# Wider matmuls in the 32-row triangular inverse and a 128-row state update, in a hybrid encoder step on eight cores

### What does this kernel compute?

```python
def step(S, inp):
    r_t, w_t, k_t, v_t, kk_t, a_t = inp
    sa = einsum('bhij,bhj->bhi', S, -kk_t)
    S = S * w_t[:, :, None, :] + sa[..., None] * (kk_t * a_t)[:, :, None, :] + v_t[..., None] * k_t[:, :, None, :]
    return S, einsum('bhij,bhj->bhi', S, r_t)
S_T, o = lax.scan(step, S0, (rh, wh, kh, vh, kk, ah))   # over all frames
```

### Which lines change?

In the inverse, `packed_twice` multiplies one 32 x 32 block by a pair of blocks that lie side by side (the power of X and the sum P), 64 columns wide; the doubling goes from six `packed_product`s (x2, p2, y4, p3, t, p4) in five hops to l1 and l4 with 32 columns and l2 and l3 with 64. The later steps move up by one hop, and one filling slot moves from 6.6 to 1.15. In the chain, k and b of a chunk are transposed into one tile `kb` (k in one half of the partitions, b in the other), and v and `sa` lie in one tile `vs` in the same way, so that the update of the state is one matmul of 128 rows per head in place of two of 64 that add up. For that, `sa` is produced in the other partition half (`side`, `slot`), heads 4 to 7 of `as` and `sa` swap halves, and the matmuls of `as` go in another order. On DVE `vb`, `y4` and `y8` are new, `p4` is `t16`, and `ra` is one operation in place of two of 64 partitions. On ACT `y4` and `t` become `x4`, `xv` is one copy in place of three, and `sa` one in place of two. The outputs of the own frames read v and `sa` through 128 rows too.

```diff
-FILL = ((0.4, 2.4, 3.6, 4.6, 5.8, 6.6, 7.6, 8.6, 9.5), (0.4, 2.4, 3.6, 4.6, 5.8, 6.6, 7.6, 8.6, 9.5))
+FILL = ((0.4, 1.15, 2.4, 3.6, 4.6, 5.8, 7.6, 8.6, 9.5), (0.4, 1.15, 2.4, 3.6, 4.6, 5.8, 7.6, 8.6, 9.5))
...
+def side(c, h):
+
+    return c ^ h // 4
+
+
 def slot(c, h):
 
-    j, par = divmod(h, 2)
-    return j + 4 * (par ^ c)
-
-
-def packed(c, s):
-
-    return s % 4 + 4 * (s // 4 ^ c)
+    return 4 * (h % 2) + 2 * c + h // 2 % 2
+
...
-I_T = Steps({p: ["u", "lk", "tk", "tv", "tb", "x2", "p2", "y4", "p3", "t", "p4", "nt", "z", "ud", "w", "e"]
-             + ["br", "kr"] * full(p) for p in PAIRS})
-I_V = Steps({p: ["x1", "uo", "lk", "y1", "y2", "p2", "p3", "p4", "dt", "z", "zt", "w", "e"] + ["br", "kr"] * full(p) for p in PAIRS})
-I_A = Steps({p: ["kt", "vt", "bt", "x2", "y4", "t", "nt", "ud1", "ud3", "w", "e"] for p in PAIRS})
+I_T = Steps({p: ["u", "lk", "kb0", "tv", "kb1", "l1", "l2", "l3", "l4", "nt", "z", "ud", "w", "e"]
+             + ["kr"] * full(p) for p in PAIRS})
+I_V = Steps({p: ["x1", "uo", "lk", "y1", "vb", "y2", "y4", "p2", "y8", "p3", "t16", "dt", "z", "zt", "w", "e"]
+             + ["lr"] * full(p) for p in PAIRS})
+I_A = Steps({p: ["kb0", "va", "kb1", "x2", "x4", "nt", "ud1", "ud3", "w", "e"] for p in PAIRS})
 I_G = Steps({p: ["p1", "t0", "t1"] for p in PAIRS})
 C_T = Steps({p: ["xv"] + each(p, "as", "sa", "up") for p in PAIRS})
 C_A = Steps({p: ["xv"] + each(p, "sa") for p in PAIRS})
...
-C_V = Steps({p: each(p, "ra", "rb", "s1", "s2") for p in PAIRS})
+C_V = Steps({p: each(p, "ra", "s1", "s2") for p in PAIRS})
 OWNED = range(PRE_PAIRS, NPAIRS)
...
+        s1, s2 = (place(f"pair{i}", [128, 2, 8, 32], at_i + 4096 + 2048 * i) for i in range(2))
...
+        kb = [[new(f"kb{i}{c}", [128, 8, CH]) for c in range(2)] for i in range(2)]
+        vs = [new(f"vs{i}", [128, 16, CH]) for i in range(2)] + [place("vs2", [128, 16, CH], at_rw + 12288)]
...
+            def packed_twice(b, lhs, pair):
+                out = PS[:, b, :].rearrange("p (s h w) -> p s h w", s=2, w=32)
+                for h in range(8):
+                    for q in (0, 2, 1, 3):
+                        mm = pe.matmul(out[quarter(q), :, h, :], lhs[quarter(q), h, :], pair[quarter(q), :, h, :], start=True, stop=True)
+                return mm
...
+                    step("kb0")
+                    turned(b5, lambda j: bk[p % 2][:, j, 0:128]).then_inc(iT, 1)
...
-                    pe.wait_ge(iA, I_A.at(p, "vt"))
-                    pe.wait_ge(iV, I_V.at(p, "y1"))
-                    step("x2")
+                    pe.wait_ge(iA, I_A.at(p, "va"))
+                    pe.wait_ge(iV, I_V.at(p, "vb"))
+                    step("l1")
                     packed_product(b3, qb, qa).then_inc(iT, 1)
                     yield it(p, 3.0)
-                    pe.wait_ge(iA, I_A.at(p, "bt"))
+                    pe.wait_ge(iA, I_A.at(p, "x2"))
                     pe.wait_ge(iV, I_V.at(p, "y2"))
                     pe.wait_ge(iG, I_G.at(p, "p1"))
-                    step("p2")
-                    packed_product(b4, qf, qd).then_inc(iT, 1)
-                    pe.wait_ge(iA, I_A.at(p, "x2"))
+                    step("l2")
+                    packed_twice(b4, qf, s1).then_inc(iT, 1)
+                    yield it(p, 4.0)
+                    pe.wait_ge(iA, I_A.at(p, "x4"))
+                    pe.wait_ge(iV, I_V.at(p, "p2"))
                     if p + 1 < NPAIRS:
                         pe.wait_ge(eA, E_A.at(p + 1, "a3"))
-                    step("y4")
-                    packed_product(b5, qe, qf).then_inc(iT, 1)
-                    yield it(p, 4.0)
-                    pe.wait_ge(iA, I_A.at(p, "y4"))
-                    pe.wait_ge(iV, I_V.at(p, "p2"))
-                    step("p3")
-                    packed_product(b3, qa, qb).then_inc(iT, 1)
+                    step("l3")
+                    packed_twice(b5, qb, s2).then_inc(iT, 1)
                     yield it(p, 5.0)
                     pe.wait_ge(iV, I_V.at(p, "p3"))
-                    step("t")
-                    packed_product(b4, qa, qd).then_inc(iT, 1)
+                    step("l4")
+                    packed_product(b3, qf, s1[:, 1]).then_inc(iT, 1)
                     yield it(p, 6.0)
-                    pe.wait_ge(iA, I_A.at(p, "t"))
-                    step("p4")
-                    packed_product(b5, qa, qe).then_inc(iT, 1)
-                    yield it(p, 7.0)
                     pe.wait_ge(iV, I_V.at(p, "dt"))
                     step("nt")
-                    packed_product(b3, qc, qb).then_inc(iT, 1)
-                    yield it(p, 8.0)
...
-                    for h in (0, 4, 2, 6, 1, 5, 3, 7):
+                    for h in (0, 4, 1, 5, 2, 6, 3, 7):
                         for c in (0, 1):
-                            s = slot(c, h)
-                            mm = pe.matmul(crossed(c, s), lk[i][half(c), s, :], v_[half(c), h, :], start=True, stop=True)
+                            at = CH * (slot(0, h) // 4 * 2 + slot(0, h) % 4)
+                            mm = pe.matmul(PS[half(side(c, h)), (B_RHS, B_UP)[c], at:at + CH], lk[i][half(c), past(h), :],
+                                           vs_[half(c), stacked(c, h), :], start=True, stop=True)
                     mm.then_inc(cT, 1)
                     for c in chunks(p):
-                        at0 = 0.45 * c
                         yield ct(p, (1.3, 5.5)[c])
                         if p == SAMPLE:
                             pe.wait_ge(st_ld, 16)
...
                             pe.wait_ge(cA, C_A.at(p, "xv"))
                         now = st_read(p, c)
                         step(f"as{c}")
-                        for j in range(4):
-                            for par in range(2):
-                                out = PS[half(c), (B_RHS, B_UP)[par ^ c], CH * j:CH * j + CH]
+                        for n in range(2):
+                            for h in (2 * n, 2 * n + 5, 2 * n + 4, 2 * n + 1):
+                                j, par = divmod(h, 2)
+                                out = PS[half(side(c, h)), (B_RHS, B_UP)[par], CH * n:CH * n + CH]
                                 mm = pe.matmul(out, at_[i][half(par), j, CH * c:CH * c + CH], now[half(par), j, :], start=True, stop=True)
                         mm.then_inc(cT, 1)
                         yield ct(p, (2.6, 6.5)[c])
-                        pe.wait_ge(cV, C_V.at(p, f"rb{c}"))
+                        pe.wait_ge(cV, C_V.at(p, f"ra{c}"))
                         pe.wait_ge(iV, I_V.at(p, "e"))
                         pe.wait_ge(iA, I_A.at(p, "e"))
                         pe.wait_ge(iG, I_G.at(p, "t1"))
                         step(f"sa{c}")
-                        for s in (0, 4, 1, 5, 2, 6, 3, 7):
-                            mm = pe.matmul(crossed(c, s), tt[i][half(c), packed(c, s), :], rhs[half(c), s, :], start=True, stop=True)
+                        for n in range(4):
+                            for h in (n, n + 4):
+                                r, s = side(c, h), slot(c, h)
+                                mm = pe.matmul(PS[half(1 - c), (B_RHS, B_UP)[h // 4], CH * n:CH * n + CH], tt[i][half(r), s, :],
+                                               rhs[half(r), s, :], start=True, stop=True)
                         mm.then_inc(cT, 1)
                         yield ct(p, (4.3, 8.3)[c])
                         pe.wait_ge(cA, C_A.at(p, f"sa{c}"))
                         step(f"up{c}")
                         for h in range(8):
                             j, par = divmod(h, 2)
-                            out = PS[half(par), B_UP, 256 + CH * j:256 + CH * j + CH]
-                            pe.matmul(out, ktok[i][half(c), h, :], v_[half(c), h, :], start=True, stop=False)
-                            mm = pe.matmul(out, btok[i][half(c), h, :], s_[half(c), slot(c, h), :], start=False, stop=True)
+                            mm = pe.matmul(PS[half(par), B_UP, 256 + CH * j:256 + CH * j + CH], kb[i][c][:, h, :], vs_[:, stacked(c, h), :],
+                                           start=True, stop=True)
...
+                    yield it(p, 1.3)
+                    dve.wait_ge(iT, I_T.at(p, "tv"))
+                    step("vb")
+                    dve.tensor_copy(vs_of(p)[half(1), 8:16].rearrange("p a w -> p (a w)"), PS[half(1), b3, :]).then_inc(iV, 1)
                     yield it(p, 2.35)
-                    dve.wait_ge(iT, I_T.at(p, "x2"))
+                    dve.wait_ge(iT, I_T.at(p, "l1"))
                     turn("y2", qf, PS[:, b3, 0:256])
-                    yield it(p, 3.4)
-                    dve.wait_ge(iG, I_G.at(p, "p1"))
-                    grow("p2", qb, qd, b4, "p2")
-                    yield it(p, 4.4)
+                    yield it(p, 3.35)
+                    dve.wait_ge(iA, I_A.at(p, "x4"))
+                    turn("y4", qb, PS[:, b4, 0:256])
+                    grow("p2", s2[:, 1], s1[:, 1], b4, "l2", 256)
+                    yield it(p, 4.35)
```

(137 more changed lines are left out.)

82 lines of the change are left out of this document (39 added, 43 removed).

### What does the profiler show before the change?

How to read it: one execution, slowest core, us unless ns; L and a number is a source line. 1 busy time by engine, 2 the same in 40 slices (tenths; PEclk the granted TensorE clock), 3 DMA queues, 4 the chain that set the end, 5 groups by cost and what they waited for, 6 DMA issues and landing times.

```text
span 1028.8 us, 43716 instructions; the slowest of 8 cores (1024.9 to 1028.8 us)
## 1 busy us (share of the span) xinstructions
PE 937.1 (91%) x20101; PEld 859.1 (84%) x20101; DVE 619.3 (60%) x1128; ACT 540.2 (53%) x1018; POOL 256.7 (25%) x248
## 2 busy tenths in 40 slices
PE   1989999999998998988999988988899999999996
PEld 1878888888887887877879876877789899999996
DVE  5574657655664574475556655555457967777533
ACT  5654655566546555555546545554345655555441
POOL 0221131213121311321112221310000336555441
PEclk9999999999999999998989998999799999999998
DMA  8210101001001001012223322011125746556561
GB/s 263 52 44 3 45 4 44 6 4 46 3 4 46 3 11 54 4 47 64 85 67 101 104 59 65 25 68 44 44 75 174 251 141 193 186 182 181 174 184 57
DMA packets 30901, 82.47 MB, mean 80 GB/s; under 512 B 3584, under 2 KB 13696, under 8 KB 30592
## 3 DMA queue, kind: packets, MB, share of 16 engines
q1 hardware_dynamic: 30720, 79.70, 25.2%
HBM read 77.98 MB, written 1.80 MB: 78 GB/s over the span
## 4 chain that ended last, share of the span: by engine, by line
PE 69%; DVE 13%; ACT 10%; issue 5%; DMA 2%; POOL 0%; DVEq 0%; SPq 0%; ACTq 0%
PE PS L805 42%; PE PS L828 7%; ACT L1077 2%; PE PS L861 2%; DMA xr<-xpre 2%; PE PS L867 2%; ACT wh L1100 2%; PE PS L1022 1%; PE PS L839 1%; ACT ktl L1183 1%; DVE sq L1500 1%; PE PS L1014 1%; DVE xr L1489 1%; PE PS L1005 1%; PE PS L819 1%
## 5 line engine op out<-in xcount | busy, mean ns | idle before, releaser
L1100 ACT ACTIVATE wh<-raw 128x1024 fp32r<-128x1024 f32 (+1 forms) x120 | 125.2, 1044 | 123.2 <-PE PS L805 116.9
L805 PE MATMUL PS<-hh,pw_hi 128*128 128x260 f32 x504 | 159.2, 316 | 9.1 <-DVE hl L1510 6.1
L1486 DVE TENSOR_TENSOR wl<-raw,wh 128x1024 fp32r<-128x1024 f32 (+1 forms) x86 | 106.4, 1239 | 69.0 <-ACT wh L1100 68.2
L805 PE MATMUL PS<-hl,pw_hi 128*128 128x260 f32 x504 | 144.8, 287 | 1.0 <-issue 1.0
L805 PE MATMUL PS<-hh,pw_lo 128*128 128x260 f32 x504 | 144.6, 287 | 0.0
L828 PEld LDWEIGHTS PS<-pack,pack 32*32 32x32 f32 x8704 | 90.7, 107 | 40.5 <-issue 14.0
L828 PE MATMUL PS<-pack,pack 32*32 32x32 f32 x8704 | 105.5, 196 | 19.4 <-issue 6.1
L1448 POOL TENSOR_SCALAR tt<-pack,parity 128x256 f32<-128x256 f32 x34 | 33.1, 984 | 317.6 <-DVE pack L1714 317.6
L805 PEld LDWEIGHTS PS<-hh,pw_hi 128*128 128x128 f32 x504 | 97.2, 193 | 18.0 <-issue 9.7
L805 PE MATMUL PS<-h2h,wh 128*128 128x260 f32 x352 | 99.5, 283 | 2.2 <-DVE h2l L1629 2.2
L805 PEld LDWEIGHTS PS<-hl,pw_hi 128*128 128x128 f32 x504 | 97.2, 193 | 4.1 <-issue 4.0
(11 more groups left out here) (258 smaller groups left out, 2337.4 us busy)
## 6 DMA issues: line engine op xcount, KB each, us to landing
raw<-w SPq DMA_DIRECT2D x96, 512.0 KB, 3.9
raw<-w_down SPq DMA_DIRECT2D x16, 512.0 KB, 4.1
xr<-xpre SPq DMA_DIRECT2D x7, 1040.0 KB, 7.0
pw_raw<-w SPq DMA_DIRECT2D x9, 512.0 KB, 14.1
raw<-w_down SPq DMA_DIRECT2D x8, 384.0 KB, 3.9
xff<-xfull SPq DMA_DIRECT2D x1, 1424.0 KB, 6.1
xres<-xfull SPq DMA_DIRECT2D x1, 1040.0 KB, 9.0
y<-xres SPq DMA_DIRECT2D x8, 130.0 KB, 2.0
```

What stands on the lines that cost most here:

```text
L805: mm = pe.matmul(PS[:, b, 0:n], wt, mov[:, kk_, c0:c0 + n], start=starts and a == 0, stop=stops and a == 2)
L1100: act.activation(wh[i][:, 0:n], raw[raw_buf[u]][:, 0:n], ACT.Copy).then_inc(hi_done, 1)
L1486: dve.tensor_tensor(wl[i][:, 0:n], raw[raw_buf[u]][:, 0:n], wh[i][:, 0:n], ALU.subtract).then_inc(lo_done["V"], 1)
```

### How long did it take before?

| | before |
|---|---|
| median of the timed runs | 1039.88 us |
| profiled execution's own time | 1030.55 us |
| its span, slowest core | 1028.8 us |
| PE / PEld busy | 937.1 us (91%) / 859.1 us (84%) |
| DVE / ACT / POOL busy | 619.3 us (60%) / 540.2 us (53%) / 256.7 us (25%) |
| chain that ended last | PE 69%, DVE 13%, ACT 10%, issue 5%, DMA 2% |

### Faster or slower?

New time over old: 0.9476, so faster.

The changed kernel takes 984.52 us (median of four runs, 982.44 to 986.24) against 1039.7 us of the kernel before, timed beside it; the ratio is 0.9476, with a 95% interval of 0.9456 to 0.9496. It is 55 us faster, where 32 us were forecast, and lies under the range of 992 to 1027 us. Some executions fall into a slower state (here one of the four of the kernel before, 1056.31 us), so the ratios, and the times under the experiments, leave such executions out.

The account below looks back on a forecast made before the run. The prediction took TensorE's own queue to bound the kernel: -2.0 us a lap, 34 us over 17 laps, less 2 us for new waits, gave 1039.9 - 32 = 1008 us, with a range of 992 to 1027.

Parts of the forecast that it names:

- outputs of the own frames: Outputs of the own frames, outside the per-lap sum: said to add little, no size given.
- the third: Per lap: new order in `as`, one hop fewer and fewer stalls at issue may give another -0.5 us.
- the 6.1 us at issue of the packed products: Profile of the kernel before: packed products alone show 6.1 us of stalls at issue, cited for the -0.5 us a lap.
- The doubling: Inverse, per lap: two packed products fewer, -1.4 us; two widened ones cost +0.35 us each, +0.7 us.
- TensorE's own queue bounds the laps: Laps: PE busy 139.82 of 150 us, so instructions taken off PE shorten them; DVE's changes are mostly hidden.
- columns might cost and not instructions: l2 and l3 of the doubling: if time grows with columns, another 0.69 us each, eating the two products saved.
- the way to the other side: Costlier columns in l2, l3, plus PE waiting over 1.3 us a lap on DVE: slightly slower, about 1045 us.
- The update: State update, 32 instructions to 16 of 128 rows: 1.13 to 0.7 us, -0.4 us each, -0.8 us a lap.
- The 2 us taken off for new waits: Hops of the doubling, each now with a transpose and an addition on DVE: new waits take 2 us off the gain.
- One reading of the trace: Between first and last `xv`: 16 laps, (747.5 - 172.3) / 16 = 35.95 us each.

### Why was the prediction wrong?

The direction and the place were right, the size was not: 32 us were forecast and 55 us came (1039.7 to 984.52 us).

**Main cause.** The gain is TensorE's stream of small matmuls, which fell from 20101 to 17317 matmuls, each with its weight load. In the mean of the eight cores TensorE is busy for 885.2 us after and 936.0 us before, 51 us less, the span is 48 us shorter, and the idle time is what it was (92.9 and 90.5 us). With the update's matmuls issued twice, the pairs of the doubling issued apart and `xv` and `as` in the old order, all else left changed, the kernel took 1030.86 us, 0.9947 of the kernel before: 90% of the gain was gone.

The steps of the sum beside what the traces show. TensorE's time is counted from the start of a matmul to the start of the next, without the waits, in the mean of the eight cores:

| step | put at | measured |
|---|---|---|
| the doubling: two packed products fewer, two wider | 12 us | 13 us (96.7 to 84.0) |
| the update of the state in half the instructions | 14 us | 18 us (39.3 to 21.5) |
| new order in `as`, one hop fewer, fewer stalls at issue | 8 us | 22 us: `as` 7 (21.4 to 14.2), `xv` 5 (16.0 to 10.9), waits at issue 10 (17.9 to 7.9) |
| outputs of the own frames | little | 4 us (9.9 to 5.7) |
| all other matmuls | nothing | 4 us |
| new waits for other engines | -2 us | -13 us (63.0 to 76.2) |
| sum | 32 us | 48 us |

The other 7 us up to 55 lie in the executions: the profiled one took 1030.55 us before and 982.44 us after, where the medians are 1039.7 and 984.52.

**The step that failed is the third: order, hop and stalls, put at -0.5 us a lap or 8 us, measured at 22 us.** It left out `xv`, which went from 1.03 to 0.63 us without an instruction less, since neighbours now write different halves of the output partitions; in the old order it took 0.90 us again. It put `as` and the stalls too low. `as` went from 0.61 to 0.39 us, and stayed at 0.40 us in the old order, so that not the order but most likely the output places of heads 4 to 7 made it. The Trainium skill ("TensorEngine Tiling (Array Packing)", Key Properties) says that different tiles of the array can load and multiply in parallel; `xv` agrees as far as it goes: 0.90 us where neighbours differ in the row half alone, 0.63 us where they differ in both halves. The hop was never removed or put back alone.

**The stalls are blocks of instructions that come late.** The instruction queue moved 158 blocks and 2.59 MB before and 137 blocks and 2.24 MB after, and 154 blocks in a kernel that issues each pair of the doubling as two products of 32 columns (the pairs apart): 17 blocks for 4352 instructions more, so 16 KB and 256 instructions a block. In no trace do two blocks start less than 3.2 us apart, while two packed products in a row are 256 instructions in 1.4 us. After such a run TensorE stands: 1.87 us in the middle of two products before, 2.00 us in the same way with the pairs apart, where eight stalls at the second halves make 13.7 us. With the pairs apart, 99% of the stalls over 0.5 us end 1.2 to 1.6 us after a block has landed. I had seen the 6.1 us at issue of the packed products and took them as a small addend; they are the sign that an instruction costs more than its columns. The Trainium skill ("Runtime: NRT & Kernel Launch", Instruction fetch mechanics) has the same blocks of 16 KiB and 256 instructions, and says that the cost of crossing one is "mostly hidden". The traces agree on the block; on the cost they don't, and the 13.7 us decide.

**The doubling, put at -1.4 + 0.7 = -0.7 us a lap or 12 us**, was right in TensorE's time: a widened product costs 1.03 us where a packed one costs 0.69, so +0.34 us each, as estimated. What it is worth in the changed kernel is far more: with the pairs apart the kernel took 1014.00 us, ratio 0.9793, or 33 us more than the changed kernel. 16 us of that are busy time, and the waits at issue grew by 22 us, to 29.9 us. The kernel before had 17.9 us of them, so the 33 us are more than this step took off it.

**That TensorE's own queue bounds the laps** was right, as its busy time and the span fell together. It is not a tight bound, though: with the update's matmuls issued twice TensorE was busy for 17.8 us more and the kernel took only 7 us more, by a ratio that is uncertain by 5 us.

**That columns might cost and not instructions** was the way to the other side that I named. With each 64-column product of the changed kernel issued twice, TensorE had as many instructions as with the pairs apart and twice their columns, and the kernel took 1016.25 us (0.9831 of the kernel before) against 1014.00 (0.9793), within the noise. So in these packed stretches the count decides: TensorE was busy for 13 us more and idle for 13 us less.

**The update, put at -0.8 us a lap or 14 us**, fell from 1.13 to 0.62 us, -1.0 us a lap, more than I took.

**The 2 us taken off for new waits** were too little: the waits for other engines grew by 13 us. The largest is at `w`, the last product but one of the inverse, where TensorE waits 13.1 us for an addition on DVE that it had not waited for before, 10.2 us of it in the last three laps, where DVE also splits weights. That the forecast was not further off is luck in so far as this miss and those above have opposite signs.

**The filling slot that moved from 6.6 to 1.15** I left at nothing. With it back in its old place the kernel took 974.34 us, ratio 0.9403 (0.9358 to 0.9448), some 8 us faster than with it moved. The two kernels were not timed side by side, and their intervals nearly touch.

**One reading of the trace was wrong**, though the sum did not use it: 480 matmuls of `xv` in the window are 15 laps, so 14 intervals and not 16, 41.1 us each and not 35.95. Over all laps it is (747.5 - 103.9) / 16 = 40.2 us before and (700.2 - 107.2) / 16 = 37.1 us after.

Two things stay open: why the update's time hides to 60% while that of the pairs does not, which was seen in the idle time of TensorE only and not traced lap by lap; and what a steady supply of instructions would give, since no run changed it without changing the number or the order of the instructions.

### What carries over to other kernels?

In a stretch of small matmuls count instructions as well as columns: if several hundred come in a row and the profile shows waits at "issue" in their midst, a matmul twice as wide in place of two is worth more than its busy time says, here 33 us for 16 us. Put small matmuls so that neighbours use different halves of both the contracted and the output partitions. A term of busy time taken alone may be half hidden even on an engine that is 91% busy, so undo the parts together as well as one by one before believing a sum. And look at what kind of time an undone part brings back: here the kernel with the pairs apart stalled at issue for 29.9 us, the kernel before for 17.9 us, so the price of undoing the part is not what the part had given.

### What did the runs show of the hardware?

- The instruction blocks of PE: 16 KB and about 256 instructions each, never under 3.2 us from the start of one to the next in any of these traces; where packed products use a block up in 1.4 us, stalls of up to 2.9 us follow. With the pairs apart, 99% of the waits at issue over 0.5 us end 1.2 to 1.6 us after a block has landed.
- A 128-row matmul with 64 weights and 64 columns costs what a 64-row one does whose neighbours write the same output half: 16 of them 0.62 us, and 16 of 64 rows in `sa` 0.62 us too (310.32 to 310.94 us in the changed kernel). In `as`, where eight write one half and eight the other, 16 of 64 rows take 0.39 us.
- 32-row products of 32 and 64 columns hold PE for 0.69 and 1.03 us per 64 instructions: twice the columns for 1.5 times the time.
- The granted clock differed between such edits, 0.966 with the pairs apart and 0.974 with them twice (means of the timed executions, on two chips where the kernel before had 0.968 and 0.969), and can cover up part of what an edit does to the array time.
